# Hybrid mixer and 32-expert MoE block: fewer warming products, the query weights in two loads, later rotary angles, and the final norm's gain spread before the last weights

**Profile.** The page is one execution under the profiler, slowest core; times in us unless marked ns, Lnnn a source line. Parts: engine busy times, 40 slices in busy tenths (PEclk is TensorE's granted clock), DMA queues, the critical chain, the costliest instruction groups (busy, mean ns, idle before and its releaser), DMA issues.

```text
span 1104.3 us, 13639 instructions
## 1 busy us (share of the span) xinstructions
PE 1030.1 (93%) x5354; PEld 507.0 (46%) x5354; DVE 273.8 (25%) x533; ACT 263.2 (24%) x508; POOL 47.6 (4%) x96
## 2 busy tenths in 40 slices
PE   9999999999999999999999999998989899898997
PEld 7979997443434343434343434343434233243433
DVE  6477775211111111111111111111111110111113
ACT  5766665311111111111211211111111111111112
POOL 2052310100000000000000000000000000000000
PEclk9999999999999999999999999999999999999999
DMA  9842479999999999999999999999999999999995
GB/s 332 315 168 97 154 288 391 418 428 427 427 429 428 428 427 430 428 429 428 428 428 428 427 429 429 429 428 428 428 428 428 428 428 429 428 428 427 427 425 209
DMA packets 40200, 431.90 MB, mean 391 GB/s; under 512 B 4011, under 2 KB 5094, under 8 KB 15334
## 3 DMA queue, kind: packets, MB, share of 16 engines
q1 hardware_dynamic: 39808, 430.89, 92.9%
q0 software_dynamic: 288, 0.55, 0.2%
q10 hardware_dynamic: 70, 0.02, 0.0%
HBM read 430.39 MB, written 1.05 MB: 391 GB/s over the span
## 4 chain that ended last, share of the span: by engine, by line
PE 66%; DMA 22%; SPq 6%; DVE 4%; ACT 1%; issue 1%; another core or an unknown queue 0%; DVEq 0%; POOL 0%; POOLq 0%; ACTq 0%
PE psum L1387 62%; DMA ring<-in_w_gu 18%; SPq L494 6%; DMA ring<-in_w_down 4%; PE psum L1777 2%; DVE small L1302 1%; DVE small L1292 1%; DVE small L1303 1%; DVE small L1297 1%; ACT small L839 1%; PE psum L1543 0%; DVE small L1299 0%; SPq L534 0%; PE psum L1763 0%
## 5 line engine op out<-in xcount | busy, mean ns | idle before, releaser
L1387 PE MATMUL psum<-ring,x 128*64 128x512 f32 x1280 | 286.8, 595 | 16.5 <-DMA ring<-in_w_gu 16.5
L1387 PE MATMUL psum<-ring,small 128*64 128x512 f32 (+1 forms) x800 | 173.6, 584 | 27.8 <-DVE small L1303 26.7
L1387 PEld LDWEIGHTS psum<-ring,x 128*64 128x64 f32 x1280 | 88.8, 137 | 198.3 <-issue 163.8
L1387 PE MATMUL psum<-arena,x 128*64 128x512 f32 x768 | 171.6, 593 | 7.9 <-DMA arena<-in_w_gu 7.9
L1292 DVE TENSOR_TENSOR small<-psum,small 128x512 f32<-128x512 f32 x31 | 21.4, 691 | 545.9 <-PE psum L1777 545.9
L839 ACT ACTIVATE small<-psum 128x512 f32<-128x512 f32 x62 | 33.6, 594 | 373.5 <-PE psum L1387 373.5
L1387 PEld LDWEIGHTS psum<-ring,small 128*64 128x64 f32 (+1 forms) x800 | 53.4, 135 | 134.8 <-issue 127.4
L1387 PEld LDWEIGHTS psum<-arena,x 128*64 128x64 f32 x768 | 56.0, 137 | 118.1 <-issue 114.2
L850 ACT ACTIVATE x<-psum 64x512 f32<-64x512 f32 x62 | 36.6, 591 | 263.6 <-PE psum L1387 262.8
L1387 PE MATMUL psum<-h_hi,w 128*128 128x256 f32 x384 | 78.7, 294 | 0.9 <-ACT arena L689 0.9
L1387 PE MATMUL psum<-x,small 128*128 128x512 f32 x136 | 65.3, 605 | 0.0
(11 more groups left out here) (256 smaller groups left out, 760.4 us busy)
## 6 DMA issues: line engine op xcount, KB each, us to landing
ring<-in_w_gu SPq DMA_DIRECT2D x79, 2048.0 KB, 42.4
arena<-in_w_gu SPq DMA_DIRECT2D x48, 2048.0 KB, 42.4
ring<-in_w_down SPq DMA_DIRECT2D x47, 2048.0 KB, 41.0
arena<-in_w_down SPq DMA_DIRECT2D x16, 2048.0 KB, 40.9
ring<-in_w_in SPq DMA_DIRECT2D x7, 2048.0 KB, 17.1
ring<-in_w_o SPq DMA_DIRECT2D x2, 2048.0 KB, 7.9
ring<-in_w_fox_out SPq DMA_DIRECT2D x1, 2048.0 KB, 7.7
ring<-in_w_mla_out SPq DMA_DIRECT2D x1, 2048.0 KB, 8.7
```

Source lines behind the costliest of these rows:

```text
L1387: return nc.tensor.matmul(o, lhsT, rhs, start=start, stop=stop, skip_group_check=True)
```

**Starting point.**

| what | before |
|---|---|
| median of 3 runs | 1105.69 us (1105.61 to 1106.53) |
| the profiled execution's own time | 1106.22 us |
| its span in the profile | 1104.3 us |
| TensorE busy | 1030.1 us (93%) |
| VectorE busy | 273.8 us (25%) |
| ScalarE busy | 263.2 us (24%) |
| memory traffic | 431.90 MB, mean 391 GB/s; 428 GB/s from 220 to 1040 us |
| DMA's mean busy share, 60 to 140 us | about 0.4 (106 to 157 GB/s) |

**Computes.**

```python
# SEQ 256, D_MODEL 1024, 8 + 8 heads, 32 experts, top 4, all float32
def token_mixer(h, positions, w_in, b_fgate, g_q_a, w_q_b, g_kv_a, w_kv_b, w_fox_out, w_mla_out, b_merge, w_o):
    proj = h @ w_in        # columns: q 512 | k 512 | v 512 | forget 8 | q latent 256 | kv latent 160 | gates 2048
    ...
    log_f = jax.nn.log_sigmoid(f_logit.astype(jnp.float32) + b_fgate.astype(jnp.float32))
    y_fox = blocked_attention(qf, kf, vf, FOX_HEAD_DIM ** -0.5, log_f_cum).reshape(B, S, FOX_WIDTH)
    ...
    ang = positions.astype(jnp.float32)[..., None] * inv_freq
    cos, sin = jnp.cos(ang), jnp.sin(ang)          # for the rotary parts of branch B
    ...
    gates = jax.nn.sigmoid(gate_logit.reshape(B, S, N_BRANCHES, D_MODEL) + b_merge)
    merged = gates[:, :, 0] * (y_fox @ w_fox_out) + gates[:, :, 1] * (y_mla @ w_mla_out)
    return merged @ w_o

def expert_ffn(xb, w_gu, b_gu, w_d, b_d):
    gu = xb @ w_gu + b_gu
    gate = jnp.minimum(gu[..., :EXPERT_FF], SWIGLU_LIMIT)
    up = jnp.clip(gu[..., EXPERT_FF:], -SWIGLU_LIMIT, SWIGLU_LIMIT)
    return ((up + 1.0) * gate * jax.nn.sigmoid(SWIGLU_ALPHA * gate)) @ w_d + b_d

def reference(x, ...):
    h = rms_norm(x, g_attn_norm)
    x = x + token_mixer(h, ...)
    x = x + moe_ffn(rms_norm(x, g_ffn_norm), ...)   # top 4 of 32 experts, every expert's 12 MB of weights are read
    return rms_norm(x, g_final)
```

**Change tried.** At the start, 7 identity products instead of 14. The 2 MB of query weights come in two loads, one for feature groups 0 to 3 and one for 4 to 7, each with its own semaphore, and the first piece of the first half is split as soon as the first load is there. The first two query tiles are made in an order by feature halves: groups 0 to 3 of both, then groups 4 to 7 of both. The block of VectorE instructions for the rotary angles moves, unchanged, from before the first split to after the split of the first two key halves (`split_lo(2)`, `split_lo(3)`), ahead of the steps on the forget logits. At the end, the last down chunk comes in three pieces (a half and two quarters), `spread_gain` is issued in the last expert before row group 2 of the last down half, and VectorE copies the spread gain before, not after, it copies the last expert's output.

```diff
+LAST_ROWS = (0, 2, 3, 4)
...
         for c in range(PRE):
             if c >= PRE_RING:
                 chunk_read(c - PRE_RING)
-            load(c, pre[c])
+            if c == C_Q:
+                (dst, src), = pre[c]
+                sp.dma_start(dst[:, 0:KT // 2, :], src[:, 0:KT // 2, :]).then_inc(q_front_here, 16)
+                load(c, [(dst[:, KT // 2:KT, :], src[:, KT // 2:KT, :])])
+            else:
+                load(c, pre[c])
...
-                src, here = ((w_gu_v[:, NE - 1, 3, :], last_gu_here) if n == NE * PER_E - 3 else
-                             (w_dn_v[:, NE - 1, 1, :], last_down_here))
-                for k in range(2):
-                    half = slice(SLOT // 2 * k, SLOT // 2 * (k + 1))
-                    sp.dma_start(expert_slot(n % BODY)[:, half], src[:, half]).then_inc(here[k], 16)
+                src, here, ends = ((w_gu_v[:, NE - 1, 3, :], last_gu_here, (0, 2, 4)) if n == NE * PER_E - 3 else
+                                   (w_dn_v[:, NE - 1, 1, :], last_down_here, LAST_ROWS))
+                for k, (lo, hi) in enumerate(zip(ends, ends[1:])):
+                    part = slice(SLOT // 4 * lo, SLOT // 4 * hi)
+                    sp.dma_start(expert_slot(n % BODY)[:, part], src[:, part]).then_inc(here[k], 16)
...
         def split_hi(j, pieces=(0, 1)):
 
-            chunk_here(act, SPLIT[j // 2])
             if j >= 2:
                 buffer_free(act, j)
             for i in pieces:
+                if j == 0 and i == 0:
+                    act.wait_ge(q_front_here, 16)
+                else:
+                    chunk_here(act, SPLIT[j // 2])
...
             if i == 1:
                 ins.then_inc(w_split, 1)
+            elif j == 0:
+                ins.then_inc(q_front_split, 1)
...
         dve.wait_ge(misc_here, 16 * 3)
         dve.wait_ge(consts, CONSTS)
+        split_lo(0)
+        for t in range(TT):
+            bank_full(dve, f"small{t}")
...
+        split_lo(1)
...
+        split_lo(2)
+        split_lo(3)
         step(nc.vector.tensor_copy(tiny[:, 20:22], pos_i[:, :]))
         ang = trig[:, 0, :].rearrange("p (t f) -> p t f", t=TT)
...
         nc.vector.tensor_scalar(ang, ang, pi, -pi, ALU.min, ALU.max).then_inc(angle_ready, 1)
-
-        split_lo(0)
...
-        split_lo(2)
-        split_lo(3)
         dve.wait_ge(f_exp, 1)
         nc.vector.tensor_scalar(fz(2), fz(1), 1.0, None, ALU.add).then_inc(f_one, 1)
...
-                dve.wait_ge(chunk_done, it * (UNROLL * PER_E) + UNROLL * PER_E)
-                nc.vector.tensor_copy(ysb[halves[1][1], 512:1024], up_bank[halves[1][1], :]).then_inc(last_y, 1)
                 for c, b in ((0, turn_bank), (1, gate_bank)):
                     dve.wait_ge(gfin_turned, c + 1)
                     nc.vector.tensor_copy(gfin[:, 512 * c:512 * c + 512], b).then_inc(gfin_ready, 1)
+                dve.wait_ge(chunk_done, it * (UNROLL * PER_E) + UNROLL * PER_E)
+                nc.vector.tensor_copy(ysb[halves[1][1], 512:1024], up_bank[halves[1][1], :]).then_inc(last_y, 1)
...
         pe.wait_ge(consts, 2)
-        stay_busy(bank[7], 14)
+        stay_busy(bank[7], 7)
...
             j = first_half + i // 2
-            halves_split(pe, j + 1)
+            if j == 0 and ks[0] == 0:
+                pe.wait_ge(q_front_split, 1)
+            else:
+                halves_split(pe, j + 1)
...
+        front, back = range(KT // 2), range(KT // 2, KT)
+        pe.wait_ge(h_split, 1)
+        for i in range(2):
+            take_bank(pe, f"qk{i}")
+            columns(bank[6 + i][:, 0:SEQ], i, HALF_OF[C_Q], front)
         pe.wait_ge(h_split, 2)
-        for i in range(8):
+        for i in range(2):
+            filled(f"qk{i}", columns(bank[6 + i][:, 0:SEQ], i, HALF_OF[C_Q], back))
+        for i in range(2, 8):
             take_bank(pe, f"qk{i}")
             filled(f"qk{i}", columns(bank[6 + i % 2][:, 0:SEQ], i, HALF_OF[C_Q]))
...
                     for j in range(4):
-                        if half and r == 0 and j % 2 == 0:
-                            pe.wait_ge(last_down_here[j // 2], 16)
+                        if half and j == 2:
+                            spread_gain()
+                        if half and r == 0 and j in LAST_ROWS:
+                            pe.wait_ge(last_down_here[LAST_ROWS.index(j)], 16)
...
                     ins.then_inc(chunk_done, 1)
-                spread_gain()
                 pe.wait_ge(y_ready, it * (2 * m) + (2 * i + 2))
```

More of the change, by code:

```diff
@@ L253, in build @@
     small_here = sem("small_here")
+    q_front_here = sem("q_front_here")
+    q_front_split = sem("q_front_split")
     misc_here = sem("misc_here")
@@ L260, in build @@
     last_gu_here = [sem(f"last_gu_here{k}") for k in range(2)]
-    last_down_here = [sem(f"last_down_here{k}") for k in range(2)]
+    last_down_here = [sem(f"last_down_here{k}") for k in range(3)]
     last_gate_full = sem("last_gate_full")
@@ L964, in _ @@
         dve.wait_ge(consts, CONSTS)
[L965 to L983, removed]
         split_lo(0)
@@ L1012, in _ @@
         split_lo(3)
+        step(nc.vector.tensor_copy(tiny[:, 20:22], pos_i[:, :]))
+        ang = trig[:, 0, :].rearrange("p (t f) -> p t f", t=TT)
+        trn = trig[:, 1, :].rearrange("p (t f) -> p t f", t=TT)
+        for t in range(TT):
+            step(nc.vector.tensor_scalar(ang[:, t, 0:HALF], ang[:, t, 0:HALF], tiny[:, 20 + t:21 + t], None,
+                                         ALU.mult))
+        step(nc.vector.tensor_copy(ang[:, :, HALF:2 * HALF], ang[:, :, 0:HALF]))
+        step(nc.vector.tensor_scalar(trn[:, :, 0:HALF], ang[:, :, 0:HALF], 1.0 / (2.0 * float(np.pi)), None,
+                                     ALU.mult))
+        step(nc.vector.tensor_scalar(trn[:, :, HALF:2 * HALF], ang[:, :, HALF:2 * HALF],
+                                     1.0 / (2.0 * float(np.pi)), 0.25, ALU.mult, ALU.add))
+        step(nc.vector.tensor_scalar(trn, trn, MAGIC, None, ALU.add))
+        step(nc.vector.tensor_scalar(trn, trn, -MAGIC, None, ALU.add))
+        for c in TWO_PI:
+            step(nc.vector.scalar_tensor_tensor(out=ang, in0=trn, scalar=-c, in1=ang, op0=ALU.mult, op1=ALU.add))
+        step(nc.vector.tensor_scalar(ang[:, :, HALF:2 * HALF], ang[:, :, HALF:2 * HALF],
+                                     float(np.pi) / 2.0, None, ALU.add))
+        pi = float(np.nextafter(np.float32(np.pi), np.float32(0)))
+        nc.vector.tensor_scalar(ang, ang, pi, -pi, ALU.min, ALU.max).then_inc(angle_ready, 1)
         dve.wait_ge(f_exp, 1)
@@ L1794, in turn @@
                             if r == 0 and of_last and half:
-                                if j % 2 == 0:
-                                    pe.wait_ge(last_down_here[j // 2], 16)
+                                if j in LAST_ROWS:
+                                    pe.wait_ge(last_down_here[LAST_ROWS.index(j)], 16)
                             elif r == 0 and j == 0:
```

**Outcome.** Run time stayed within half a per cent, up by 0.29%.

The changed kernel takes 1109.05 us (median of 11 executions, 1107.76 to 1111.81) against 1106.2 us (1105.61 to 1106.76, 11 executions). The ratio is 1.0029, 95% interval 1.0021 to 1.0037: slower by 2.85 us. The profiled execution took 1108.76 us, with a span of 1106.9 us and a mean granted clock of 0.997 (1104.3 us and 1.000 before).

A forecast was written before the change was run, and what follows sets the result against it. The prediction took transfers to bound the middle (220 to 1040 us) and TensorE the mixer before it. Start -1.5, angles +2.1 and tail +0.4 sum to +1.0 us, giving 1106.6 us, range 1103.8 to 1108.4.

The forecast's parts named there:

- A microsecond in the mixer is one at the end: Mixer, bound by TensorE: slots come free at its pace, so a microsecond moved there moves the end by about one.
- The start gains 1.5 us: Front: with seven warming products and query tiles by feature halves, the query tiles begin about 1.5 us earlier.
- Without the angles ahead of it, the first piece of the split is no longer the limit: Front: query tiles need only the first split piece, no longer the limit without the angles (16.04 to 19.33 us).
- The angles give 2.1 us back: Mixer: 3.3 us of angle steps before the addition Ln waits for make it about 2.1 us later against that chain.
- That the loss ends when the wait does: Mixer, at Ln and the next tile's copy: the delay entered as 2.1 us, netting about +0.6, with no slower products added.
- strongest risk: Start: with less warming TensorE's clock rises later or falls, a third of small products at half rate, adding 3 to 4 us.
- The end costs 0.4 us: Tail: spreading first fills a 0.36 us wait but uncovers the last output's copies, closing at about 1094.8 instead of 1094.39.
- The third piece of the last weights gains nothing: Tail: the third piece of the last down weights can gain nothing behind the spread.

**Why the prediction was too low.**

The forecast was 1106.6 us, in a range of 1103.8 to 1108.4, from a sum of +1.0 over the time then known for the kernel before (1105.69 us). The changed kernel took 1109.05 us, 2.85 us more than the kernel before measured beside it (1106.2). The sum had the right sign, but the range was missed by 0.65 us, and a slowdown of over 0.2% had been given a chance of 0.09. Part of the 1109.05 is that the kernel before itself measured 1106.2 beside it and not 1105.69, but 1105.69 and 2.85 make 1108.54, which is outside as well.

**The main cause of the measured outcome** is the place of the rotary angles, 3.3 us of short dependent VectorE steps that now stand between the split of the key halves and the addition that Ln needs. Moved alone in the kernel before, they took it from 1106.27 to 1109.93 us; put back in the changed kernel, they took it from 1109.05 to 1106.36 us. The cost has two parts. TensorE waits 2.81 us instead of 0.87 for ScalarE to empty a bank, which is 1.94 us. Behind that wait its clock can fall: in the traced execution the granted clock was 0.50 from 42 to 44 us, and 102 products took 19.19 us instead of 17.68. Ten identity products put into that wait, with the angles moved alone, brought 1109.93 us down to 1108.28; in the changed kernel the same products brought 1109.05 down to 1108.28 only, which is not clear of the scatter. How often the clock falls is known from mean clocks alone: seven of eight executions with the angles moved alone had 0.996 to 0.997, and four of eleven of the changed kernel 0.995 to 0.997, where the kernel before has 0.998 to 1.000.

Point by point:

- **A microsecond in the mixer is one at the end.** Right. The shift of 2.01 us at the end of those 102 products was still 1.89 us at the last expert, a thousand microseconds later.
- **The start gains 1.5 us.** The size was right: 1.44 us up to the end of the sixth tile. The small products began at 9.06 us (forecast 9.3), the query tiles at 20.2 (forecast 20.3). With only the new start, the angles and the end put back, the kernel gave 1104.92 us against 1106.27; that ratio, 0.9993 (0.9983 to 1.0002), is not clear of no change. One wait was not foreseen, though it did not keep the small products from starting earlier than forecast: TensorE stood still for 0.64 us among the first products, for a small load of a gain.
- **Without the angles ahead of it, the first piece of the split is no longer the limit.** It was not the limit, but the move of the angles is not why. With the angles put back ahead of it in the changed kernel, that piece was ready at 19.19 us and the query tiles began at 20.36 without waiting for it; with the angles moved alone in the kernel before, they began at 21.90 and no earlier than the 21.85 of before. So the move gained nothing at the start, and its cost bought nothing.
- **The angles give 2.1 us back.** The mechanism was right: they hold the addition, Ln, a copy and TensorE, in this order. The wait grew by 1.94 us, and the seventh tile started 0.50 us late where +0.6 was forecast.
- **That the loss ends when the wait does.** This step failed. The sum priced the wait as 2.1 us of time and took the products behind it at their old pace. In the trace they ran at half the clock from about 41.1 to 44.5 us, which cost 1.51 us. In medians the filled wait gave back 1.65 us with the angles moved alone and 0.77 us in the changed kernel. The forecast did name the clock as its strongest risk, but saw it at the start, behind the fewer warming products; there the small products ran at full pace in every trace (32 records in 11.62 us). The right place to look was the longest idle stretch that the change makes.
- **The end costs 0.4 us.** Mis-sized, and this term failed too. The copies came uncovered as forecast (a wait of 0.89 us before the closing products), but with the old end put back the median fell by 1.44 us and the mean by 1.05. From the first of the last expert's down products to the closing ones it is 10.1 us in all three traces with the new end. With the old end it is 9.57 and 9.56 in two traces that wait about 0.36 us for the last piece of the weights, and 8.99 to 9.09 in the three that do not wait for it. So the cost is 0.5 us in the one case and 1.1 us in the other. The forecast took the wait of the one profile for a constant.
- **The third piece of the last weights gains nothing.** Right as far as seen: with the spread ahead of them, the last eight products start without a wait.

The terms as measured, in medians, are -1.35 us for the start (1104.92 against 1106.27), +1.44 for the end (1106.36 against 1104.92) and +2.69 for the angles (1109.05 against 1106.36). They make +2.78, and must, since each is the difference of two neighbours in one row of kernels; what they add is the shares. Against the forecast's -1.5, +0.4 and +2.1 the end is off by 1.0 us and the angles by 0.6. In the traced execution it is the other way round: the fall of the clock is 1.51 us and the end off by 0.1. Which of the two weighs more in a typical execution stays open. By these medians each was needed to leave the range: with the wait filled the changed kernel took 1108.28 us, and 1.0 us less for the end makes 1108.0.

On the clock, TensorE: Matmul & The Clock Gate of the Trainium skill, Part 1, says that the ratio recorded for the gate is only ever half or full, apart from a state that takes several busy cores, and this kernel runs on one. The trace agrees: 0.50 between 42 and 44 us, and values between only in stretches that hold a change. The same part says that the number of slow products at the start differs from run to run of one kernel. The traces here are of different kernels with the same first instructions, and they are in line with it: from the first warming product to the first product on x, 28 records took 6.13 us in the kernel before and 5.48, 5.60 and 5.21 us in the three others that have 14 warming products.

**What to carry to other kernels.**

First ask what a move is to gain, and read in the trace whether the thing it frees was late at all: here it was not, once the load was cut in two. Work on an idle engine is free only where nothing waits behind it in program order: before a block is moved, find the next thing that its new successors release, here one 16-column addition in front of Ln in front of a bank. Price a new TensorE wait of some microseconds twice, once as time and once as the slower products that may follow, and if it can't be removed, products that compute nothing in it can win back the second part (1.65 us in the kernel with the angles moved alone, 0.77 us, within the scatter, in the changed one). Work that stands behind the last products may be covering a copy: moving it ahead of them shows the copy.

**What the runs showed that was not expected.**

- The same wait of 2.81 us was followed by a fall of the granted clock in one traced execution (0.50 from 42 to 44 us) and by none in another (1.00 throughout), in kernels that run the same products around that wait, 1.5 us apart. What decides was not isolated.
- At the very start the profile's granted clock reads 1.00 while products of the identity run at 0.22 us a record (28 in 6.13 us); later the same products take 0.12 us (20 in 2.40 us). There the pitch of the products tells the pace, and the clock column does not.
- Kernels with the new start scatter more than the kernel before: 1104.27 to 1108.20 us in ten executions against 1105.36 to 1107.70 in 29. Fourteen warming products narrowed this (1104.90 to 1107.09 in eleven) and did not remove it.
